# A weighted sum over gathered expert rows: the last tile with whole 128x128 diagonals, one sum in two banks, and a store in halves

## The edit

Only the last tile changes. Its diagonals become whole (128 columns), and four of them lie in the memory of the eight half ones; each pick is multiplied by itself, in two 128x128 products of 512 columns, into one sum in two banks (`low_sum`), with the residual added by the identity at the first pick. `cross` and `take_sum` are gone for this tile: ScalarE squares the two banks directly, with a sum for each half, and VectorE adds the two sums. The gain is put into its banks at pick 100 and copied to SBUF at pick 104, and the scaling reads the sum from the banks. The output is stored in two halves, the first as soon as its half is scaled.

```diff
--- before.py
+++ after.py
@@ -576,7 +576,9 @@
         cut = Cut(work[:, lasting.at:])
         h_now, hf_tile = cut(DM), [cut(DM), cut(DM)]
         hf_t = cut(DM)
-        diag = [cut(CHUNK) for _ in range(DIAGS)]
+        diag_mem = cut(DIAGS * CHUNK)
+        diag = [diag_mem[:, n * CHUNK:(n + 1) * CHUNK] for n in range(DIAGS)]
+        whole_diag = [diag_mem[:, n * P:(n + 1) * P] for n in range(DIAGS // 2)]
         picks = cut(PICKS).bitcast(I32)
         pick_now = cut(TOPK).bitcast(I32)
         gates, gate_sum, gate_scale = cut(PICKS), cut(PHEADS), cut(PHEADS)
@@ -587,7 +589,7 @@
         pos, pos_hl = cut(TOPK).bitcast(U32), found.bitcast(U32)
         dots, scored_gelu = cut(TOPK), cut(TOPK)
         state = cut(HEADS * P)
-        f_stat, n_stat = stat[:, 0:4], stat[:, 4:8]
+        f_stat, n_stat, last_sum = stat[:, 0:4], stat[:, 4:8], stat[:, 8:9]
         ring = [ring_mem[:, n * 2 * DM:(n + 1) * 2 * DM] for n in range(RING)]
 
         NL, Q_SCALE, W = len(LEVELS), HD ** -0.5, 2 * P
@@ -646,6 +648,7 @@
                  "second", "root_made", "done", "stored")
         U = {n: sem("u_" + n) for n in names}
         got = [sem(f"got{n}") for n in range(RING)]
+        first_half, last_gain = sem("first_half_out"), sem("last_gain_kept")
         key_product, w_score_kept, state_zero = sem("key_product"), sem("w_score_kept"), sem("state_zero")
 
         STEPS = 35
@@ -843,8 +846,11 @@
                         sp.wait_ge(D["state_made"], nth(3, 1, 2))
                         sp.dma_start(idle_place, a["wc"][4, :, :]).then_inc(U["weights_in"], 16)
                 store(TILES - 2)
-                store(TILES - 1)
-                sp.wait_ge(X["out_stored"], 16 * TILES)
+                sp.wait_ge(first_half, 1)
+                sp.dma_start(out[SEQ - P:, 0:HALF], hf_tile[(TILES - 1) % 2][:, 0:HALF]).then_inc(X["out_stored"], 16)
+                sp.wait_ge(X["out_made"], TILES)
+                sp.dma_start(out[SEQ - P:, HALF:], hf_tile[(TILES - 1) % 2][:, HALF:]).then_inc(X["out_stored"], 16)
+                sp.wait_ge(X["out_stored"], 16 * (TILES + 1))
 
             @block.scalar
             def _(act):
@@ -1015,8 +1021,12 @@
                     j, k = q % PICKS // TOPK, q % TOPK
                     if k == 0:
                         act.wait_ge(X["gates_scaled"], q // TOPK + 1)
-                    act.wait_ge(X["used"], USED0 + q + 1 - DIAGS)
-                    A.activation(diag[k % DIAGS], pair_ident, ACT.Copy, scale=gates[:, ds(j * TOPK + k, 1)]).then_inc(X["weights_made"], 1)
+                    if q < (TILES - 1) * PICKS:
+                        act.wait_ge(X["used"], USED0 + q + 1 - DIAGS)
+                        A.activation(diag[k % DIAGS], pair_ident, ACT.Copy, scale=gates[:, ds(j * TOPK + k, 1)]).then_inc(X["weights_made"], 1)
+                    else:
+                        act.wait_ge(X["used"], USED0 + max(q + 1 - DIAGS // 2, (TILES - 1) * PICKS - DIAGS + 2 * (q % 4) + 2))
+                        A.activation(whole_diag[k % (DIAGS // 2)], ident, ACT.Copy, scale=gates[:, ds(j * TOPK + k, 1)]).then_inc(X["weights_made"], 1)
 
                 def pick(t, j, k):
                     n = t * PICKS + j * TOPK + (k + 1)
@@ -1024,7 +1034,8 @@
                     A.activation(scored_gelu[:, k:k + 1], dots[:, k:k + 1], ACT.Gelu).then_inc(X["gelu_made"], 1)
                     act.wait_ge(X["gelu_made"], n)
                     act.wait_ge(X["weights_made"], n)
-                    A.activation(diag[k % DIAGS], diag[k % DIAGS], ACT.Copy, scale=scored_gelu[:, k:k + 1]).then_inc(X["diag_made"], 1)
+                    of = diag[k % DIAGS] if t < TILES - 1 else whole_diag[k % (DIAGS // 2)]
+                    A.activation(of, of, ACT.Copy, scale=scored_gelu[:, k:k + 1]).then_inc(X["diag_made"], 1)
                     if n + 1 < TILES * PICKS:
                         gated_identity(n + 1)
 
@@ -1064,13 +1075,22 @@
                                 next_root(t + 1)
                             if q == TURNED:
                                 turned(t + 1)
-                        if q == PICKS - 1:
+                        if q == PICKS - 1 and not last:
                             cross(t)
+                        if last and q == 104:
+                            act.wait_ge(X["fin_gain"], TILES)
+                            act.wait_ge(X["scored"], TILES * PHEADS)
+                            A.activation(hf_t[:, 0:HALF], bank[0], ACT.Copy)
+                            A.activation(hf_t[:, HALF:], bank[1], ACT.Copy).then_inc(last_gain, 1)
                         if t > 0 and q == 3:
                             final_sum(t - 1)
                         if t > 0 and q == 7:
                             final_root(t - 1)
-                final_sum(TILES - 1)
+                act.wait_ge(X["used"], USED0 + TILES * PICKS)
+                for half in range(2):
+                    cols = slice(half * HALF, (half + 1) * HALF)
+                    m = A.activation(h_now[:, cols], low_sum[half], ACT.Square, accum_out=(f_stat[:, 0:1], last_sum)[half])
+                m.then_inc(X["f_sumsq"], 1)
                 final_root(TILES - 1)
 
             @block.vector
@@ -1289,10 +1309,16 @@
                 def final_out(t):
                     dve.wait_ge(X["f_root"], t + 1)
                     vc.link(V.reciprocal(f_stat[:, 3:4], f_stat[:, 2:3]))
-                    dve.wait_ge(X["fin_gain"], t + 1)
+                    if t < TILES - 1:
+                        dve.wait_ge(X["fin_gain"], t + 1)
+                    else:
+                        dve.wait_ge(last_gain, 1)
                     for half in range(2):
                         cols = slice(half * HALF, (half + 1) * HALF)
-                        m = V.scalar_tensor_tensor(hf_tile[t % 2][:, cols], hf_tile[t % 2][:, cols], f_stat[:, 3:4], bank[half], ALU.mult, ALU.mult)
+                        of = hf_tile[t % 2][:, cols] if t < TILES - 1 else low_sum[half]
+                        m = V.scalar_tensor_tensor(hf_tile[t % 2][:, cols], of, f_stat[:, 3:4], bank[half] if t < TILES - 1 else hf_t[:, cols], ALU.mult, ALU.mult)
+                        if t == TILES - 1 and half == 0:
+                            m.then_inc(first_half, 1)
                     m.then_inc(X["out_made"], 1)
 
                 def unit(w, k):
@@ -1398,7 +1424,8 @@
                         unit(n - FIRST_WINDOW, k)
                         if k == 11 and n + 1 < TILES * PHEADS:
                             gate(n + 1, (j + 1) % PHEADS)
-                take_sum(TILES - 1)
+                dve.wait_ge(X["f_sumsq"], TILES)
+                vc.link(V.tensor_tensor(f_stat[:, 0:1], f_stat[:, 0:1], last_sum, ALU.add))
                 final_mean(TILES - 1)
                 final_out(TILES - 1)
 
@@ -1662,14 +1689,25 @@
                         if not last:
                             for s, u in deltas(q, t + 1):
                                 delta(s, u)
-                        if q == 1:
+                        if last:
+                            if q == 0:
+                                pe.wait_ge(X["h_made"], t + 1)
+                                for half in range(2):
+                                    m = PE.matmul(low_sum[half], ident, h_now[:, half * HALF:(half + 1) * HALF], start=True, stop=False)
+                                m.then_inc(X["h_used"], 1)
+                            pe.wait_ge(X["diag_made"], t * PICKS + q + 1)
+                            for half in range(2):
+                                m = PE.matmul(low_sum[half], whole_diag[k % (DIAGS // 2)], ring[k % RING][:, DM + half * HALF:DM + (half + 1) * HALF],
+                                              start=False, stop=(q == PICKS - 1))
+                            m.then_inc(X["used"], 1)
+                        elif q == 1:
                             pe.wait_ge(X["h_made"], t + 1)
                             for half in range(2):
                                 cols = slice(half * HALF, (half + 1) * HALF)
                                 PE.matmul(low_sum[half][low], pair_ident[low], h_now[low, cols], start=True, stop=False)
                                 m = PE.matmul(high_sum[half][high], pair_ident[high], h_now[high, cols], start=True, stop=False)
                             m.then_inc(X["h_used"], 1)
-                        if k % 2 == 1:
+                        if k % 2 == 1 and not last:
                             pe.wait_ge(X["diag_made"], t * PICKS + q + 1)
                             for half in range(2):
                                 for odd in range(2):
@@ -1684,6 +1722,8 @@
                             weight_product(late_half(t, j, k))
                         if t > 0 and q == FIN_GAIN:
                             fin_gain(t - 1)
+                        if last and q == 100:
+                            fin_gain(t)
                         n = t * PHEADS + j + 1 + AHEAD
                         if not last:
```

(1 more changed line is left out.)

## What the kernel has to compute

```python
u = expert_u[experts]                       # (tokens, 128, 1024)
act = gelu(einsum('td,tkd->tk', h_t, u))
vv = expert_v[experts]
out = einsum('tk,tkd->td', gates * act, vv)
h = h + out
return rms_norm(h, norm_final_gain)
```

## Where the time went without the edit

| what | value |
|---|---|
| median of three runs | 3042.99 us (3036.92 to 3043.96) |
| profiled execution, own time | 3039.46 us |
| its span | 3037.5 us |
| PE / DVE / ACT / POOL busy | 74% / 72% / 48% / 41% |
| gathers' DMA queue, share of 16 engines | 85.5% |
| chain that ended last | DMA 41%, PE 25%, DVE 12%, ACT 6% |

### One profiled run, no edit

How to read it: one execution, slowest core, us unless ns; L and a number is a source line. 1 busy time by engine, 2 the same in 40 slices (tenths; PEclk the granted TensorE clock), 3 DMA queues, 4 the chain that set the end, 5 groups by cost and what they waited for, 6 DMA issues and landing times.

```text
span 3037.5 us, 39425 instructions
## 1 busy us (share of the span) xinstructions
PE 2261.7 (74%) x13068; PEld 1068.0 (35%) x13068; DVE 2186.5 (72%) x5446; ACT 1447.1 (48%) x4171; POOL 1250.4 (41%) x1168
## 2 busy tenths in 40 slices
PE   8988778767886788767786778867786677665655
PEld 4446344224432344324442344323331333221211
DVE  1464777668877878678877877778876777676664
ACT  3532454445665555435655555444453444443333
POOL 0000444443444445444444444544544444544443
PEclk9999899888998899989998989998898888888887
DMA  3251999999999999999999999999999999999997
GB/s 124 80 187 54 384 419 417 420 396 411 399 420 421 418 415 412 419 420 407 399 418 420 418 407 403 419 420 405 413 420 421 406 402 408 403 418 421 421 421 321
DMA packets 192169, 1154.64 MB, mean 380 GB/s; under 512 B 20704, under 2 KB 47968, under 8 KB 60384
## 3 DMA queue, kind: packets, MB, share of 16 engines
q0 software_dynamic: 147456, 1073.81, 85.5%
q1 hardware_dynamic: 30048, 56.32, 5.2%
q10 hardware_dynamic: 14464, 22.02, 2.0%
HBM read 1136.35 MB, written 15.73 MB: 379 GB/s over the span
## 4 chain that ended last, share of the span: by engine, by line
DMA 41%; PE 25%; DVE 12%; ACT 6%; issue 5%; POOL 4%; SPq 0%; POOLq 0%; DVEq 0%; ACTq 0%
DMA ring_mem<-in_experts,work 40%; PE bank L1678 13%; DVE ring_mem L1378 6%; POOL ring_mem L747 4%; PE bank L1625 3%; PE bank L1410 3%; PE bank L1579 2%; ACT work L1027 1%; DMA work<-in_x 1%; ACT work L1024 1%; ACT L919 1%; DMA kept_tiles<-ring_mem 1%; ACT L1024 1%; PE bank L1679 1%; DVE ring_mem L1306 1%
## 5 line engine op out<-in xcount | busy, mean ns | idle before, releaser
L747 POOL DMA_INDIRECT ring_mem<-in_experts,work x1024 | 1189.8, 1162 | 1459.9 <-PE bank L1679 1281.2
L1378 DVE CUSTOM_DVE_ANT_0 ring_mem<-ring_mem,work 128x1024 f32<-128x1024 f32 x1024 | 1251.4, 1222 | 532.6 <-DMA ring_mem<-in_experts,work 517.8
L1678 PE MATMUL bank<-ring_mem,work 64*64 64x512 f32 x4096 | 1190.2, 704 | 494.4 <-ACT work L1027 487.0
L1679 PE MATMUL bank<-ring_mem,work 64*64 64x512 f32 x4096 | 1190.3, 704 | 0.0
L1024 ACT ACTIVATE work<-work 128x1 f32<-128x1 f32 x1024 | 206.2, 201 | 1238.2 <-DVE work L1378 1179.0
L1678 PEld LDWEIGHTS bank<-ring_mem,work 64*64 64x64 f32 x4096 | 290.9, 150 | 1127.4 <-ACT work L1027 709.9
L1027 ACT ACTIVATE work<-work 128x64 f32<-128x64 f32 x1024 | 357.1, 349 | 33.7 <-issue 0.2
L1019 ACT ACTIVATE work<-kept,work 128x64 f32<-128x64 f32 x1024 | 341.0, 333 | 11.0 <-issue 11.0
L1679 PEld LDWEIGHTS bank<-ring_mem,work 64*64 64x64 f32 x4096 | 291.0, 150 | 0.0
L1410 PE MATMUL bank<-work 128*128 128x128 f32 x1080 | 189.6, 315 | 130.6 <-ACT work L864 58.0
L1410 PEld LDWEIGHTS bank<-work 128*128 128x128 f32 x1080 | 156.4, 214 | 259.6 <-issue 79.4
(11 more groups left out here) (290 smaller groups left out, 2296.5 us busy)
## 6 DMA issues: line engine op xcount, KB each, us to landing
ring_mem<-in_experts,work POOLq DMA_INDIRECT x1024
work<-in_wc ACTq DMA_DIRECT2D x31, 512.0 KB
ring_mem<-in_w_query SPq DMA_DIRECT2D x16, 576.0 KB, 8.1
late<-in_wc SPq DMA_DIRECT2D x16, 512.0 KB, 3.5
work<-kept_tiles SPq DMA_DIRECT2D x42, 128.0 KB
x_all<-in_w_out SPq DMA_DIRECT2D x1, 4096.0 KB, 14.2
work<-in_x SPq DMA_DIRECT2D x8, 512.0 KB, 11.7
out<-work SPq DMA_DIRECT2D x8, 512.0 KB
```

Source lines behind the costliest of these rows:

```text
L747: G.indirect_dma_start(ring[k % RING], None, a["experts"], bass.IndirectOffsetOnAxis(ap=pick_now[:, k:k + 1], axis=0)).then_inc(got[k % RI ...
L1378: V.tensor_tensor_reduce(out=row, in0=row, in1=hf_tile[t % 2], scale=1.0, scalar=0.0, op0=ALU.mult, op1=ALU.add, accum_out=dots[:, k:k + 1 ...
L1678: PE.matmul(low_sum[half][high if odd else low], of[low], row[low], start=(q == 1 and odd == 1), stop=(q == PICKS - 1))
L1679: m = PE.matmul(high_sum[half][low if odd else high], of[high], row[high], start=(q == 1 and odd == 1), stop=(q == PICKS - 1))
```

## On the chip

About level: a run takes 0.18% less time than it did.

| | before | after |
|---|---|---|
| median of 20 runs, us | 3042.2 (3036.92 to 3048.52) | 3035.82 (3027.89 to 3046.15) |
| profiled execution, own time / span, us | 3039.46 / 3037.5 | 3034.01 / 3031.8 |
| start of the last dot to the end of the span, us | 15.33 | 10.82 |
| first to last dot of the last tile, us | 319.39 | 318.61 |

The ratio of after to before is 0.9982, with a 95% interval of 0.9974 to 0.9989, so the change wins 3.3 to 7.9 us, 6.4 in the median: under 0.3%, as forecast, and with the 4.9 us of the sum inside the interval.

A forecast was written before the change was run, and what follows sets the result against it. The prediction took the DMA gathers, full at 421 GB/s, to set the pace. At the end, -0.7, -4.1, +0.4 and -0.5 sum to -4.9 us, from 3042.99 to 3038.1; forecast 3038 us, 8 times in 10 between 3033 and 3043.

The forecast's parts named there:

- The stream of gathers stays as it is, since it is full: Through the last tile: DMA is full at 421 GB/s, so freeing buffers pick by pick leaves the last gather's landing unchanged.
- The last pick gets shorter on TensorE, -0.7 us: Last pick's products: waiting for two whole products instead of four groups of 64x64 products saves 0.7 us.
- Copies and additions go, -4.1 us: Behind the last product: the crossed copies and straight additions, from 3026.12 to 3030.18, disappear, saving 4.1 us.
- the square from two banks and the wider diagonal cost +0.4: At the end: squaring two banks in two passes, with a second read-out and wider diagonal, adds 0.4 us.
- The store in halves, -0.5 us: Last tile's output store of 512 KB: having half of it already under way saves 0.5 us.
- The rival, that whole products at the lower clock hold up the stream: Last tile: whole products exceed 2.49 us a pick; 0.2 us more on 128 picks gives 3064 us; chance of slower 0.03.

## Afterwards

### Why the prediction was right in the total, and where one term missed

The main cause of the measured outcome, 6.4 us less in the median of 20 runs (3.3 to 7.9), is the shorter path behind the last product: four copies out of the banks and four passes of VectorE over 64x512 are gone, and the square reads the banks directly. From the first read of a bank to the table load of the root it takes 1.29 us where it took 5.22. With the old copies, additions, square and single store put back behind the changed last tile the kernel was no faster than before (ratio 1.0003, 0.9993 to 1.0012). With the last tile left as it was and only the new end, crossed quarters of the sum left out, it had the full gain (ratio 0.9983, 0.9972 to 0.9993). The two together put the gain in the end, to within their intervals, which leave room for 2 us or so elsewhere.

The prediction's steps, each with what was measured:

- **The stream of gathers stays as it is, since it is full.** Right. The DMA moved 421 GB/s in the window from 2900 to 2960 us before and after. In the executions of before, of after and of four variants of the change the last tile took 318.6 to 320.6 us from its first to its last dot, with buffers freed singly (318.6, 319.4, 319.5, 320.6) or in pairs (319.4, 320.1).
- **The last pick gets shorter on TensorE, -0.7 us.** Wrong: this is the term that was mis-sized. From the first product of the last pick to the first read of a bank it was 2.04 us before and 2.02 after. The step divided 111.8 us of busy time by 240 rows and took 0.47 us for one 128x128 product of 512 columns. But each such product is two rows: the last pick of two products shows "x4" and 1.98 us, and with one of its two products left out it showed "x2" and 1.13 us, and the end came 0.82 us sooner. Two picks as 64x64 products are eight products of two rows each (sixteen rows, which the description of the kernel before counts as sixteen products), four rows side by side, so four groups of 0.43 us. One whole pick is two products of two rows, one after the other: again four of 0.43 us. Two of the four 64x64 quarters of a whole diagonal hold only zeros, and the measured times show no saving for them: a pick costs twice the array time, and the last wait stays the same.
- **Copies and additions go, -4.1 us; the square from two banks and the wider diagonal cost +0.4.** Right in the first (4.06 us, and it came back as 4.06 with the old end), too dear in the second. The two squares with their read-outs overlap and take 1.29 us where one of 1024 columns took 1.16, and the diagonal of 128 columns added 0.04. Net -3.9 against the -3.7 of the sum.
- **The store in halves, -0.5 us.** Right: from the last issue to the end of the span 2.40 us against 2.99, and with the single store put back the end was 0.67 us longer.
- **The rival, that whole products at the lower clock hold up the stream.** It did not come about, but the reason for which it was held unlikely was wrong. By the same row count the prediction put a pick at 1.8 us at the lower clock. The trace of after has a stretch at that clock:

```profile
2812.09 0.34 PEld L1700 LDWEIGHTS bank<-ring_mem,work 128*128 128x128 f32 x1 [0.35 <-issue]
2812.95 0.34 PEld L1700 LDWEIGHTS bank<-ring_mem,work 128*128 128x128 f32 x1 [0.52 <-issue]
2813.80 0.34 PEld L1700 LDWEIGHTS bank<-ring_mem,work 128*128 128x128 f32 x1 [0.52 <-issue]
2814.65 0.34 PEld L1700 LDWEIGHTS bank<-ring_mem,work 128*128 128x128 f32 x1 [0.52 <-issue]
```
```profile
2812.00:2814.00 2.00, 2.00 (x4) 0.87 (x3) 1.45 (x4) 0.77 (x3) 0.00 (x0) 0.50 1.01 422
```

  The weight loads, one for each row of a product, start 0.85 us apart at a granted clock of 0.50 (the third number from the end of the window's line). Four rows make a pick, so it would take an estimated 3.4 us, more than the stream's 2.49. What saved the forecast is that such stretches were few and short. The clock was back at 1.00 from 2816 to 2850 us and 0.98 in the mean from 2702 to 3020 us, and the pace of 2.49 us a pick held. The prediction had not counted on that, so this step was right by luck.

The measured terms sum to -4.5 us and the prediction's to -4.9: the missing 0.7 of TensorE was partly made up by the cheaper square and by a store that gave 0.1 more. That the total came out so near is in part luck, as these errors have opposite signs. What is left open is the distance from 4.5 to the median's 6.4. It lies inside the interval, and the profiles can't settle it: ahead of the change's reach, at the first dot of the last tile, the six executions already differ by 5.8 us (2697.38 to 2703.22). One part of it may be the clock in the last pair, told below, which would add up to 1.5 us to those executions of before in which it was low. How often it was low was not measured, and no run shows that it lengthened the median: the kernel with half diagonals and the new end, in whose trace it was low, gained as much as the change.

The Trainium skill's page "FP8 and Floating Point Precision", in "TensorE Precision Notes", says that true FP32 makes four passes through the array. Of the rows here, each of the two entries of a product is 0.43 us for 512 columns at the upper clock of 2.4 GHz, or about two cycles a column (0.43 x 2400 / 512 = 2.0), and the trace agrees with four per column in all.

### What to carry to other kernels

Where a full DMA stream sets the pace, as it did here, look for the gain in what follows the last landing; it can be read off the timeline piece by piece: here -4.5 us, nearly all of it passes that only carried a sum from one place to another. Before a row's count is used as a divisor, match it with the count of products in the code; and where small blocks run side by side in the array, as they did here, a whole block that contains their zeros need not be faster at the last step (2.02 us against 2.04). An idle engine can take the doubled array time, as TensorE did here, as long as its time for a pick (four rows at 0.43 us, 1.73 us) stays under the stream's (2.49 us). Work that time out for the lower clock too: there it was an estimated 3.4 us, over the stream's.

### What the runs showed of the hardware

Doubling TensorE's array time for a pick in the last tile raised its clock. From 2702 to 3020 us the granted clock was 0.81 and 0.80 in the two executions with half diagonals, and 0.98 in each of the four with whole ones. In the window from 2900 to 2960 us it was 0.85 and 0.80 with TensorE busy 33.5 and 36.5 of 60 us, and 1.00 and three times 0.97 with 49.5 to 51.3 of 60.

With half diagonals it is a matter of luck which level (2.4 or 1.2 GHz) the last pair meets. The same four groups took 2.04 us up to the first read of a bank in before, at a clock of 1.00, after TensorE had worked on the pair ahead at the lower clock and waited 1.21 us. With half diagonals and the new end they took 3.57 us, at 0.56, after a pair that began at the upper clock and a wait of 2.43 us. With whole diagonals the last pick took 1.98 us on TensorE after the change, and 1.98 in each of the two other profiles that had the whole last pick. The Trainium skill's page "TensorE: Matmul & The Clock Gate", in "HAM oscillation — how this bites in real kernels", describes a loop whose products take less time than the DMA wait behind them and in which TensorE falls back to the lower clock again and again. The traces of the half diagonals agree in the falling back (0.80 and 0.81), but not at every pair, as the last one of before ran at the upper clock.
